# Hybrid decoder layer on 8 cores: when the first weights are asked for, where the second rope table lies, and the order of the first slot

## The chip, the cores and the metric

The kernel runs on 8 NeuronCores of one Trainium2 chip, each with its own prompt of 2048 tokens and 16 of the 128 samples. All cores run the same program and nothing passes between them. The metric is device time in microseconds (us) of the slowest core.

## What is computed

One layer of a decoder trunk. The model width is 1024, the sequence 2048:

```
h = rmsnorm(x, g_mix) * (1 + scale_m) + shift_m        # six modulations = silu(c) @ w_ada + b_ada
q, k, v, g_ret, x_lru, g_lru = split(h @ w_in)         # six parts of 512 columns
o  = retention(rotary(q), rotary(k), v)                # 4 heads of 128, chunks of 128 tokens, state carried
hl = rg_lru(causal_conv4(x_lru))                       # gated recurrence over the 2048 tokens
x  = x + gate_m * (concat(silu(g_ret)*norm(o), hl*gelu(g_lru)) @ w_out)
h  = rmsnorm(x, g_ffn) * (1 + scale_f) + shift_f
x  = x + gate_f * ((gelu(causal_conv3(h @ w_up_conv)) * (h @ w_up_gate)) @ w_down)
y  = rmsnorm(x, g_final)
```

The samples go through the same layer, one token each, from given states. The retention, recurrence and convolution states are outputs too.

## The kernel before, in words

The five engines run programs written out by hand (`pe_program`, `act_program`, `dve_program`, `pool_program`, `sp_program`); each engine takes its instructions in the order in which they stand, and they wait for each other by counted semaphores (`full5`: TensorE has filled PSUM bank 5; `free5`: it has been read). There are three parts.

The prologue. SyncE (SP) asks for the small inputs, the first four token tiles of x (`xe0` to `xe3`, L359), the first rope table (`tab`, L360), the fifth tile of x (`xt`, L393), the mask, the samples' x (`xsT`, L364) and the samples' states. A 512 KB load of SP takes rows of 4 KB, one to each of 128 partitions. GpSimd (POOL) waits until the four tiles of x have landed, then asks for weights on its own DMA queue, converted from f32 to bf16 on the way: four blocks of w_ada (`wada0` to `wada3`, 1 MB each as written, 2 MB as read), `win0`, `win1`, the small `wr` and `wi`, `win4`, `win5`, `win2`, `win3`, later two more w_ada blocks and w_out. TensorE makes the modulations of each w_ada block (`pe_ada`, L564), and with a broadcast matmul a row of shifts or of scales (`pe_row`, L572), which ScalarE copies to `sh_row` and `gs_row`. VectorE then scales the four tiles (`dve_scale`, L1258) and adds the shift (L1229), TensorE transposes them (`pe_x`, L586), ScalarE copies the result to `hT0`.

16 slots, one for each tile T of 128 tokens. A slot has q and k (`pe_qk`, L594), the rotary step on VectorE (`dve_rope`, L1288 to L1292, which reads `tab`), the transpose of q and k (`pe_qkT`, L716), the LRU projections (`pe_L1`, L606: bank 2 from `win4`, bank 3 from `win5`), their convolution (`dve_conv`, L1344), the transpose of tile T+4, v and the gate (`vg`, also L594, from `win2` and `win3`), scores (L666), and in the next slot the gates (L615, L617), output and state (L677, L683) of the tile before. Slot 0 also takes q, k and the LRU projection of tile 1. The table of the next tile is asked for by SP when the rotary step has read the old one (`rot`, L413), since there is one buffer `tab`. Sample work is put at fixed slots (`pe_bg`, `dve_bg`, `pool_bg`): the sum of squares of the samples (`ss1`, L724) in slot 1, their norm (`dve_s_norm`, L1498 to L1503) in slot 2.

The FFN, four stages of 512 tokens, bound by TensorE. The change leaves it as it is.

The two lines that set when POOL asks for the first weights:

```
    for T in range(4):
        e.wait_ge(xsem(S, T), 16)
```

Of the kernel before, what the change touches and what calls it, by code (L numbers as in the profile page):

```python
# [597 lines left out]
def pe_L1(e, B, S, F, i):  # L598
    s, c = divmod(i, 4)
    hT = B["hT%d" % (s % 2)]  # L600
    e.wait_ge(S["free5"], F.up("5", "x", 4 * s + 3))
    for j, bank in ((4, "2"), (5, "3")):
        e.wait_ge(S["d_win%d" % j], 16)
        pe_fill(e, S, F, bank, "L1", i)
        for kc in range(8):
            m = e.matmul(B["ps" + bank][:, :], B["win%d" % j][:, kc, cols(c)], hT[:, kc, :], start=kc == 0, stop=kc == 7)  # L606
        m.then_inc(S["full" + bank], 1)
# [124 lines left out]
def pe_bg(e, B, S, F, tau):  # L732
# [3 lines left out]
    if tau == 1:  # L736
        e.wait_ge(S["cst"], 1)
        e.wait_ge(S["s_sq"], 1)
        pe_sum(e, B, S, F, "3", "ss1", B["s_sq"])
# [1371 lines left out]
```

## Time and profile before

| what | value |
|---|---|
| three runs | 964.6, 964.68, 1066.43 us; median 964.68 us |
| profiled execution, its own time | 964.82 us |
| its span (core 3, the slowest) | 962.9 us, so 1.9 us lie around it |
| cores 0 to 7, span | 954.6, 951.5, 961.2, 962.9, 951.4, 956.6, 951.1, 955.4 us |
| TensorE busy | 854.6 us, 89% of the span |
| VectorE, ScalarE, GpSimd busy | 566.9, 428.2, 284.4 us |
| DMA busy share, in tenths, first ten of 40 slices of 24 us | 8 9 9 9 8 6 4 4 7 4 |
| chain that ended last | TensorE 72%, VectorE 11%, DMA 7%, issue 6% |

The busy shares are means over the whole span. The change touches only the first tenth of it, so the stretch from 0 to about 120 us has to be read by itself. Times in the text are us from the start of the span. A DMA queue's row gives its packets, the megabytes written and the time that its packets took as a share of the 16 DMA engines' time; q0 is POOL's queue, q1 SP's. A load of 512 KB is 144 packets (128 rows, and one small one for each engine).

### The profile page before, as it was taken

What the parts mean: (1) busy time and instruction counts of PE and PEld (TensorE: products, weight loads), DVE (VectorE), ACT (ScalarE), POOL (GpSimd) and SP (SyncE); (2) the same over time, 40 slices, a digit from 0 to 9 for tenths busy, and PEclk for the clock granted to TensorE, in tenths of its full rate; (3) what the DMA queues carried; (4) which work ended last, traced back from release to release, by engine and by line L of the source; (5) the groups of instructions that cost most, each with busy time, mean ns of one, the idle gap of its engine ahead of it and who ended that gap; (6) DMA issues with size and microseconds to landing.
All of it is one profiled execution on the core that took longest, in us unless ns stands there. A gap on an engine that the chain in (4) does not pass through costs nothing.

```text
span 962.9 us, 16208 instructions; the slowest of 8 cores (951.1 to 962.9 us)
## 1 busy us (share of the span) xinstructions
PE 854.6 (89%) x5244; PEld 426.5 (44%) x5244; DVE 566.9 (59%) x1001; ACT 428.2 (44%) x719; POOL 284.4 (30%) x400
## 2 busy tenths in 40 slices
PE   0457788999888889999999889999999999999996
PEld 0433454454444444444445554444444444444442
DVE  0063698878888687675464422576426763366643
ACT  3023779778586475572233312344324433243310
POOL 3121656545457454361114022011231103300000
PEclk9997899999899998888889889999999999999999
DMA  8999864474535365699999943310152002330002
GB/s 190 173 179 184 151 163 89 94 164 138 118 107 132 73 171 153 171 172 145 198 243 179 169 101 66 88 44 1 28 132 83 25 1 67 87 103 29 1 28 83
DMA packets 51906, 108.94 MB, mean 113 GB/s; under 512 B 10336, under 2 KB 20208, under 8 KB 50544
## 3 DMA queue, kind: packets, MB, share of 16 engines
q0 software_dynamic: 19920, 53.22, 34.6%
q1 hardware_dynamic: 31904, 54.68, 17.6%
q8 instruction: 45, 0.74, 0.3%
q14 instruction: 37, 0.30, 0.1%
HBM read 124.60 MB, written 21.82 MB: 152 GB/s over the span
## 4 chain that ended last, share of the span: by engine, by line
PE 72%; DVE 11%; DMA 7%; issue 6%; POOL 2%; ACT 1%; DVEq 0%; SPq 0%; POOLq 0%; ACTq 0%
PE ps L842 16%; PE ps L846 16%; PE ps L874 14%; PE ps L594 9%; PE ps L707 6%; DMA sb_wada<-w_ada 3%; PE ps L606 2%; PE ps L788 2%; DMA sb_tab<-c_rope 1%; DVE sb_m L1288 1%; DVE sb_rot L1292 1%; DMA sb_xe<-xp 1%; PE ps L586 1%; PE ps L929 1%; PE ps L572 1%
## 5 line engine op out<-in xcount | busy, mean ns | idle before, releaser
L842 PE MATMUL ps<-sb_hT,sb_wc 128*128 128x512 bf16 x704 | 172.3, 389 | 1.2 <-DVE sb_ac L1561 1.2
L846 PE MATMUL ps<-sb_hT,sb_wg 128*128 128x512 bf16 x704 | 172.1, 389 | 0.0
L1561 DVE SCALAR_TENSOR_TENSOR sb_ac<-ps,sb_vfm,sb_ac 128x511 f32<-128x511 f32 (+1 forms) x176 | 131.8, 749 | 56.0 <-ACT sb_ac L1137 39.4
L594 PE MATMUL ps<-sb_win,sb_hT 128*128 128x512 bf16 x512 | 129.6, 411 | 9.5 <-DVE sb_m L1290 5.2
L846 PEld LDWEIGHTS ps<-sb_hT,sb_wg 128*128 128x128 bf16 x704 | 69.8, 100 | 88.0 <-issue 20.2
L842 PEld LDWEIGHTS ps<-sb_hT,sb_wc 128*128 128x128 bf16 x704 | 69.9, 100 | 87.1 <-issue 19.8
L1136 ACT ACTIVATE sb_ucar<-ps 128x2 f32<-128x2 f32 x88 | 15.2, 172 | 200.0 <-PE ps L842 199.8
L874 PE MATMUL ps<-sb_wdn_hi,sb_aT 128*128 128x512 bf16 x448 | 103.0, 382 | 0.0
L1597 DVE TENSOR_TENSOR sb_yt<-ps,sb_gate_f 128x512 f32<-128x512 f32 x32 | 21.8, 690 | 109.8 <-PE ps L874 61.9
L1760 POOL TENSOR_TENSOR sb_h<-sb_xt,sb_sh_row 128x1024 bf16<-128x1024 f32 x28 | 68.7, 2454 | 58.6 <-DVE sb_xt L1258 43.3
L594 PEld LDWEIGHTS ps<-sb_win,sb_hT 128*128 128x128 bf16 x512 | 51.6, 104 | 77.7 <-issue 38.6
L1137 ACT ACTIVATE sb_ac<-ps,sb_vfm 128x512 f32<-128x512 f32 x88 | 68.1, 773 | 0.2 <-issue 0.2
L874 PEld LDWEIGHTS ps<-sb_wdn_hi,sb_aT 128*128 128x128 bf16 x448 | 44.1, 99 | 53.5 <-issue 1.6
L606 PE MATMUL ps<-sb_hT,sb_win 128*128 128x512 bf16 x256 | 60.7, 391 | 2.4 <-DMA sb_win<-w_in 2.4
L874 PE MATMUL ps<-sb_wdn_lo,sb_aT 128*128 128x512 bf16 x256 | 61.9, 386 | 0.5 <-DVE sb_s_xn L1633 0.5
L1571 DVE TENSOR_TENSOR sb_aT<-sb_ac,ps 128x512 bf16<-128x512 f32 x88 | 59.7, 678 | 1.6 <-ACT sb_ac L1143 1.6
L1143 ACT ACTIVATE sb_ac<-sb_ac 128x512 f32<-128x512 f32 x88 | 55.3, 629 | 7.8 <-DVE sb_ac L1561 7.8
L1964 POOL TENSOR_SCALAR sb_ms<-sb_ss 128x1 f32<-128x1 f32 x16 | 3.0, 186 | 173.6 <-ACT sb_junk L1191 149.3
L993 ACT ACTIVATE sb_hT<-ps 128x1024 bf16<-128x1024 bf16 x32 | 32.9, 1029 | 46.7 <-PE ps L586 44.7
L1191 ACT ACTIVATE sb_junk<-sb_yt 128x1024 bf16<-128x1024 f32 x13 | 13.7, 1057 | 85.4 <-DMA sb_yt<-x_scr 50.9
L1750 POOL TENSOR_SCALAR sb_ms<-sb_ss 128x1 f32<-128x1 f32 x32 | 7.8, 243 | 133.3 <-ACT sb_aT L988 69.9
L564 PE MATMUL ps<-sb_scT,sb_wada 128*128 128x17 bf16 x384 | 11.7, 172 | 36.2 <-DMA sb_wada<-w_ada 34.5
(252 smaller groups left out, 1302.5 us busy)
## 6 DMA issues: line engine op xcount, KB each, us to landing
sb_wada<-w_ada POOLq DMA_DIRECT2D x12, 1024.0 KB, 11.6
sb_tab<-c_rope SPq DMA_DIRECT2D x16, 512.0 KB, 7.3
sb_xt<-x_scr SPq DMA_DIRECT2D x16, 512.0 KB, 3.9
yp<-sb_yt SPq DMA_DIRECT2D x15, 512.0 KB, 4.8
sb_xt<-xp SPq DMA_DIRECT2D x12, 512.0 KB, 5.4
sb_win<-w_in POOLq DMA_DIRECT2D x6, 1024.0 KB, 48.2
sb_x1t<-xp POOLq DMA_DIRECT2D x12, 512.0 KB, 6.4
x_scr<-sb_x1t SPq DMA_DIRECT2D x12, 512.0 KB, 6.5
```

What stands on the lines that cost most here:

```text
L594: i = e.matmul(ps, hT[:, kc, cols(T % 4)], B["win%d" % j][:, kc, :], start=kc == 0, stop=kc == 7)
L606: m = e.matmul(B["ps" + bank][:, :], B["win%d" % j][:, kc, cols(c)], hT[:, kc, :], start=kc == 0, stop=kc == 7)
L707: i = e.matmul(B["ps" + bank][:, :], lhsT, B["wout"][:, kc, cols(cb, 512)], start=kc == 0, stop=kc == 7)
L842: i = e.matmul(B["ps" + bu][:, :], wc[:, c, kc, :], B["hT0"][:, kc, :], start=kc == 0, stop=kc == 7)
L846: i = e.matmul(B["ps" + bg][:, :], wg[:, c, kc, :], B["hT0"][:, kc, :], start=kc == 0, stop=kc == 7)
L874: i = e.matmul(B["ps" + bank][:, :], B["aT"][:, m, cols(t)], wdn(B, m)[:, cols(cb, 512)], start=m == order[0], stop=m == order[-1])
L993: e.activation(norm_out(B, T)[:, :, cols(T % 4)], B["ps5"][:, :].bitcast(BF16).rearrange("p (k t) -> p k t", k=8), AF.Copy).then_inc(S["fr ...
L1137: e.activation(B["ac%d" % (m % 3)][:], B["ps" + bu][:, :], AF.Identity, bias=B["vfm"][:, cfb + m:cfb + m + 1], scale=B["vfm"][:, cfw + m * ...
L1143: e.activation(B["ac%d" % ((m - 1) % 3)][:], B["ac%d" % ((m - 1) % 3)][:], AF.Gelu_apprx_tanh).then_inc(S["u_gelu"], 1)
L1561: i = e.scalar_tensor_tensor(ac[:, sh:512], B["ps" + bu][:, 0:512 - sh], B["vfm"][:, o:o + 1], ac[:, sh:512], ALU.mult, ALU.add)
L1571: e.tensor_tensor(B["aT"][:, m - 1, :], B["ac%d" % ((m - 1) % 3)][:], B["ps" + bg][:, :], ALU.mult).then_inc(S["free" + bg], 1)
L1760: e.tensor_tensor(B["h"][:], B["xt"][:], B["sh_row"][:], ALU.add).then_inc(S["hh"], 1)
```

## The change

1. POOL no longer waits for the four tiles of x; its twelve weight loads are issued first.
2. The table of tile 1 has a buffer of its own, `tab1` (where `gate_m` is written later), and SP asks for it behind `tab` in the prologue. Later tables still go to `tab`; that of tile 2 is asked for in slot 1.
3. Slot 0: on TensorE q and k of tile 1 come ahead of the second LRU half of tile 0 and of the transpose of q and k; `pe_x` of tile 4 ahead of both. ScalarE takes the square of tile 5 ahead of the v copy, and VectorE scales tile 5 at the end of its part of slot 0 and not at the beginning of slot 1.
4. The samples' norm moves to the prologue: the square of `xsT` on ScalarE stands ahead of the copies to `sh_row`, the sum on TensorE between the second and the third w_ada block, the norm on VectorE ahead of the scale of tile 4.
5. The last tile's transposed output keeps its bank (0) through a helper `ret_bank`; nothing moves there.

```diff
@@ sp_program
     e.dma_start(out=B["tab"][:], in_=G["c_rope"][cols(0)]).then_inc(S["d_tab"], 16)
+    e.dma_start(out=B["tab1"][:], in_=G["c_rope"][cols(1)]).then_inc(S["d_tab1"], 16)
@@ sp_slot
-    if tau + 1 < NT:
-        e.wait_ge(S["rot"], tau + 1)
+    if 1 <= tau < NT - 1:
+        e.wait_ge(S["rot"], tau + 1 if tau >= 2 else 1)
@@ pe_program
             pe_row(e, B, S, F, "23"[hb], ("sh", hb), hb, lambda k: B["modT"][:, 0, k, 16:17])
+            if hb == 1:
+                e.wait_ge(S["cst"], 1)
+                e.wait_ge(S["s_sq"], 1)
+                pe_sum(e, B, S, F, "7", "ss1", B["s_sq"])
@@ pe_L1
+def pe_L1_half(e, B, S, F, i, half):
     s, c = divmod(i, 4)
     hT = B["hT%d" % (s % 2)]
+    j, bank = ((4, "2"), (5, "3"))[half]
     e.wait_ge(S["free5"], F.up("5", "x", 4 * s + 3))
+    e.wait_ge(S["d_win%d" % j], 16)
+    pe_fill(e, S, F, bank, "L1", i)
+    for kc in range(8):
+        m = e.matmul(B["ps" + bank][:, :], B["win%d" % j][:, kc, cols(c)], hT[:, kc, :], start=kc == 0, stop=kc == 7)
+    m.then_inc(S["full" + bank], 1)
@@ pe_slot
-    if T != 1:
-        pe_L1(e, B, S, F, T)
-    pe_x(e, B, S, F, tau + 4)
-    pe_qkT(e, B, S, F, T)
     if T == 0:
+        pe_L1_half(e, B, S, F, 0, 0)
+        pe_x(e, B, S, F, 4)
         pe_qk(e, B, S, F, 1)
+        pe_L1_half(e, B, S, F, 0, 1)
+        pe_qkT(e, B, S, F, 0)
         pe_L1(e, B, S, F, 1)
+    else:
+        if T != 1:
+            pe_L1(e, B, S, F, T)
+        pe_x(e, B, S, F, tau + 4)
+        pe_qkT(e, B, S, F, T)
@@ act_program
     for T in range(4):
         act_square(e, B, S, F, T, B["he%d" % T][:])
+    e.wait_ge(S["d_xs"], 16)
+    e.activation(B["s_sq"][:], B["xsT"][:], AF.Square).then_inc(S["s_sq"], 1)
     for bank, half in (("2", 0), ("3", 1)):
         act_row(e, B, S, F, bank, "sh", half, B["sh_row"])
@@ act_slot
         act_L1(e, B, S, F, 1)
+        act_square(e, B, S, F, 5, B["h"][:])
-    if tau + 5 < NT + 4:
+    if 1 <= tau < NT - 1:
         act_square(e, B, S, F, tau + 5, B["h"][:])
@@ act_bg
     if tau in (2, 3):
+        e.wait_ge(S["rot"], 2)
         act_row(e, B, S, F, "3", "gm", tau - 2, B["gate_m"])
@@ dve_program
+        if hb == 1:
+            e.wait_ge(S["full7"], F.up("7", "ss1"))
+            e.tensor_scalar(B["s_ms"][:], B["ps7"][:, 0:NS], 1.0 / D, EPS, ALU.mult, ALU.add).then_inc(S["free7"], 1)
...
+    e.wait_ge(S["s_rs"], 1)
+    dve_s_norm(e, B, S, "xsT", 0, "g_mix", c).then_inc(S["s_h"], 1)
     for tau in range(NT):
@@ dve_slot
-    dve_scale(e, B, S, F, tau + 4)
     if T != 1:
+        dve_scale(e, B, S, F, tau + 4)
         dve_rope(e, B, S, F, T)
...
     if T == 0:
         dve_rope(e, B, S, F, 1)
         dve_conv(e, B, S, F, 1, c)
+        dve_scale(e, B, S, F, 5)
@@ pool_program
-    for T in range(4):
-        e.wait_ge(xsem(S, T), 16)
     for hb in range(4):
         pool_load_ada(e, G, B, S, F, hb)
...
     for T in range(4):
         pool_rr(e, B, S, F, T, c)
+    e.wait_ge(S["free7"], F.up("7", "ss1"))
+    e.tensor_tensor(B["s_rs"][:], B["s_ms"][:], B["nhalf"][:], ALU.pow).then_inc(S["s_rs"], 1)
```

TensorE before, in the prologue, from the second w_ada block on. In this and the following pieces `sb_wada` 198, 170, 137, 138 are the w_ada blocks 0 to 3; `sb_win` 105, 106, 107, 108, 109, 110 are `win0`, `win1`, `win4`, `win5`, `win2`, `win3`; `sb_rot_149` is tile 0's.

```order
L564 MATMUL ps<-sb_scT,sb_wada_170 128x17 x32
L572 MATMUL ps<-sb_ident,sb_modT 128x128 x4
L564 MATMUL ps<-sb_scT,sb_wada_137 128x17 x32
L572 MATMUL ps<-sb_ident,sb_gsm 128x128 x4
L564 MATMUL ps<-sb_scT,sb_wada_138 128x17 x32
```

TensorE before, in slot 0, from the first LRU half of tile 0 to the v of tile 0:

```order
L606 MATMUL ps<-sb_hT_143,sb_win_107 128x512 x8
L606 MATMUL ps<-sb_hT_143,sb_win_108 128x512 x8
L586 MATMUL ps<-sb_identb,sb_h 128x128 x8
L716 MATMUL ps<-sb_identb,sb_rot_149 128x128 x8
L594 MATMUL ps<-sb_win_105,sb_hT_143 128x512 x8
L594 MATMUL ps<-sb_win_106,sb_hT_143 128x512 x8
L606 MATMUL ps<-sb_hT_143,sb_win_107 128x512 x8
L606 MATMUL ps<-sb_hT_143,sb_win_108 128x512 x8
L594 MATMUL ps<-sb_win_109,sb_hT_143 128x512 x8
```

TensorE in the changed kernel, the same place of the prologue, with its own line numbers (L574 is L564 of before, L582 L572, L744 L724, L596 L586, L604 L594, L621 L606, L736 L716).

```order
L574 MATMUL ps<-sb_scT,sb_wada_170 128x17 x32
L582 MATMUL ps<-sb_ident,sb_modT 128x128 x4
L744 MATMUL ps<-sb_s_sq,sb_ones 128x16 x8
L574 MATMUL ps<-sb_scT,sb_wada_137 128x17 x32
L582 MATMUL ps<-sb_ident,sb_gsm 128x128 x4
L574 MATMUL ps<-sb_scT,sb_wada_138 128x17 x32
```

TensorE in the changed kernel, the same place of slot 0:

```order
L621 MATMUL ps<-sb_hT_143,sb_win_107 128x512 x8
L596 MATMUL ps<-sb_identb,sb_h 128x128 x8
L604 MATMUL ps<-sb_win_105,sb_hT_143 128x512 x8
L604 MATMUL ps<-sb_win_106,sb_hT_143 128x512 x8
L621 MATMUL ps<-sb_hT_143,sb_win_108 128x512 x8
L736 MATMUL ps<-sb_identb,sb_rot_149 128x128 x8
L621 MATMUL ps<-sb_hT_143,sb_win_107 128x512 x8
L621 MATMUL ps<-sb_hT_143,sb_win_108 128x512 x8
L604 MATMUL ps<-sb_win_109,sb_hT_143 128x512 x8
```

The sum over the samples' squares now stands between the w_ada blocks 1 and 2, and q and k of tile 1 stand ahead of what needs `win5`.

SP in the changed kernel, the loads on its queue up to the samples' x (`sb_tab_178` is `tab1`); before, the row of `sb_tab_178` is not there.

```order
L364 DMA sb_xe_158<-xp 128x1024
L364 DMA sb_xe_160<-xp 128x1024
L364 DMA sb_xe_162<-xp 128x1024
L364 DMA sb_xe_164<-xp 128x1024
L365 DMA sb_tab<-c_rope 128x1024
L366 DMA sb_tab_178<-c_rope 128x1024
L399 DMA sb_xt<-xp 128x1024
L369 DMA sb_maskT<-c_maskT 128x128
L370 DMA sb_xsT<-xsT 128x128
```

The samples' x is the ninth load of this row, with eight ahead of it on the queue.

## Rows read from the trace of the kernel before

**Rows 1.** Timeline of POOL at the start: start us, us, engine line op.

```profile
1.23 0.12 POOL L1701 MEMSET sb_nhalf<- 128x16 f32 x1
14.59 2.35 POOL L1737 DMA_DIRECT2D sb_wada<-w_ada  x4 [13.25 <-DMA sb_xe<-xp]
```

**Rows 2.** Chain that ended last, in order of time: start us, us, what.

```profile
50.30 1.30 DVE sb_xe L1258
...
70.78 13.78 DMA sb_tab<-c_rope
84.72 1.23 DVE sb_m L1288
...
100.35 1.01 PE ps L586 x8
...
114.44 1.22 DVE sb_m L1288
```

**Rows 3.** DMA queues at the start, stretches 4:10 (SP alone), 19:20 (POOL).

```profile
q1 hardware_dynamic: 427, 1.24, 91.8%
...
q0 software_dynamic: 19, 0.16, 104.4%
```

**Rows 4.** DMA queues, one queue alone: stretches 26:36 and 10:14.

```profile
q0 software_dynamic: 227, 1.73, 102.3%
...
q1 hardware_dynamic: 416, 1.51, 105.2%
```

**Rows 5.** DMA queues, both loaded: stretches 69:83, 105:110, 440:446.

```profile
q0 software_dynamic: 268, 1.94, 80.3%
q1 hardware_dynamic: 263, 1.00, 21.4%
...
q0 software_dynamic: 192, 0.39, 58.3%
q1 hardware_dynamic: 186, 0.70, 42.7%
...
q0 software_dynamic: 327, 0.66, 99.6%
q1 hardware_dynamic: 326, 0.06, 9.4%
```

**Rows 6.** SP's queue in 64:86 and 68:69; DMA issues at 7.2 and 64.3: KB, us to landing.

```profile
q1 hardware_dynamic: 288, 1.05, 14.6%
...
q1 hardware_dynamic: 9, 0.04, 14.5%
...
sb_xsT<-xsT SPq DMA_DIRECT2D x1, 64.0 KB, 10.0
...
sb_xt<-xp SPq DMA_DIRECT2D x1, 512.0 KB, 12.8
```

**Rows 7.** Timeline of TensorE: start us, us, engine line op.

```profile
38.56 1.01 PE L564 MATMUL ps<-sb_scT,sb_wada 128*128 128x17 bf16 x32 [2.53 <-DMA sb_wada<-w_ada]
40.43 2.05 PE L572 MATMUL ps<-sb_ident,sb_gsm 128*128 128x128 f32 x8 [0.87 <-DVE sb_gsm L1223]
45.51 1.01 PE L564 MATMUL ps<-sb_scT,sb_wada 128*128 128x17 bf16 x32 [3.04 <-DMA sb_wada<-w_ada]
...
75.16 3.62 PE L594 MATMUL ps<-sb_win,sb_hT 128*128 128x512 bf16 x16
...
108.14 1.94 PE L724 MATMUL ps<-sb_s_sq,sb_ones 128*128 128x16 f32 x16
```

**Rows 8.** Timeline of VectorE, ScalarE and POOL in slots 0 and 1.

```profile
73.40 0.15 DVE L1348 COPY sb_xcar<-ps 128x3 f32<-128x3 f32 x1
88.39 2.45 DVE L1344 SCALAR_TENSOR_TENSOR sb_xc<-ps,sb_vfm,sb_xc 128x511 f32<-128x511 f32 x3
...
93.91 1.05 ACT L988 ACTIVATE sb_h<-sb_xt 128x1024 bf16<-128x1024 f32 x1
...
61.83 2.35 POOL L1760 TENSOR_TENSOR sb_h<-sb_xt,sb_sh_row 128x1024 bf16<-128x1024 f32 x1 [7.30 <-DVE sb_xt L1258]
```

More of the change, by code:

```diff
@@ L262, in allocate @@
     at(gm, "gate_f", [128, D])
+    at(gm, "tab1", [128, 2, 8, 64])
     xt = gm + 4096
@@ L348, in out_banks, with ret_bank @@
     return LAST_BANKS[n % 3], LAST_BANKS[(n + 1) % 3]
+def ret_bank(T):
+    return "0" if T == NT - 1 else "6"
 def sp_program(e, G, B, S, F):
@@ L598, in pe_L1 @@
 def pe_L1(e, B, S, F, i):
+    for half in range(2):
+        pe_L1_half(e, B, S, F, i, half)
+def pe_L1_half(e, B, S, F, i, half):
     s, c = divmod(i, 4)
     hT = B["hT%d" % (s % 2)]
+    j, bank = ((4, "2"), (5, "3"))[half]
     e.wait_ge(S["free5"], F.up("5", "x", 4 * s + 3))
[L602 to L607, printed above, removed]
+    e.wait_ge(S["d_win%d" % j], 16)
[3 more added lines that the diff above has]
+    m.then_inc(S["full" + bank], 1)
 def pe_L2(e, B, S, F, i):
@@ L642, in pe_slot @@
     if tau >= 2:
-        pe_retT(e, B, S, F, tau - 2, "6")
+        pe_retT(e, B, S, F, tau - 2, ret_bank(tau - 2))
     pe_bg(e, B, S, F, tau)
@@ L698, in pe_O @@
     s, t = divmod(T, 4)
-    retb = "0" if T == NT - 1 else "6"
+    retb = ret_bank(T)
     e.wait_ge(S["free" + retb], F.up(retb, "retT", T))
@@ L735, in pe_bg @@
         pe_ada(e, B, S, F, ADA_SLOT[tau])
[L736 to L739, printed above, removed]
     if tau in (2, 3):
@@ L965, in act_program @@
         act_x(e, B, S, F, T)
-    e.wait_ge(S["d_xs"], 16)
-    e.activation(B["s_sq"][:], B["xsT"][:], AF.Square).then_inc(S["s_sq"], 1)
     for tau in range(NT):
@@ L1071, in act_slot @@
     e.activation(B["sg%d" % (T % 2)][:], B["ps1"][:, :], AF.Tanh, scale=0.5).then_inc(S["tg"], 1)
-    if tau + 5 < NT + 4:
+    if 1 <= tau < NT - 1:
         act_square(e, B, S, F, tau + 5, B["h"][:])
     if tau >= 2:
-        act_catr(e, B, S, F, tau - 2, "6")
+        act_catr(e, B, S, F, tau - 2, ret_bank(tau - 2))
     act_bg(e, B, S, F, tau, c)
@@ L1280, in dve_rope @@
     e.wait_ge(S["full01"], F.up("01", "qk", T))
-    e.wait_ge(S["d_tab"], 16 * (T + 1))
+    if T == 1:
+        e.wait_ge(S["d_tab1"], 16)
+    else:
+        e.wait_ge(S["d_tab"], 16 * max(T, 1))
+    tab = B["tab1"] if T == 1 else B["tab"]
     if T >= 1:
@@ L1286, in dve_rope @@
     m2 = B["m2"][:, :].rearrange("p (h t d) -> p h t d", h=8, t=2)
-    cos, sin = B["tab"][:, 0], B["tab"][:, 1]
+    cos, sin = tab[:, 0], tab[:, 1]
     e.tensor_tensor(m1, v, cos.unsqueeze(2).broadcast_to([128, 8, 2, 64]), ALU.mult)
@@ L1379, in dve_ret @@
     if t >= 2:
-        e.wait_ge(S["full6"], F.up("6", "retT", t - 2))
+        e.wait_ge(S["full" + ret_bank(t - 2)], F.up(ret_bank(t - 2), "retT", t - 2))
     e.tensor_tensor(B["ret%d" % (t % 2)][:], B["gn"][:], B["sg%d" % (t % 2)][:], ALU.mult).then_inc(S["ret"], 1)
@@ L1429, in dve_bg @@
         e.scalar_tensor_tensor(B["gsf"][:], B["modT"][:, 4, :, 16], 1.0, V(B, "g_ffn"), ALU.add, ALU.mult).then_inc(S["gsf"], 1)
-    if tau == 1:
-        e.wait_ge(S["full3"], F.up("3", "ss1"))
-        e.tensor_scalar(B["s_ms"][:], B["ps3"][:, 0:NS], 1.0 / D, EPS, ALU.mult, ALU.add).then_inc(S["free3"], 1)
-    if tau == 2:
-        e.wait_ge(S["s_rs"], 1)
-        dve_s_norm(e, B, S, "xsT", 0, "g_mix", c).then_inc(S["s_h"], 1)
     if tau == 8:
```

5 lines of the change are left out of this document (1 added, 4 removed).

## The prediction

> **What bounds the kernel now.** I began with the page's slices of DMA share (in the table above): the 16 DMA engines are nearly full in the first four, so the kernel's first 100 us are not those of the rest. The timeline of POOL shows why its weights start late: 13.25 us of waiting for x [rows 1]. The chain of waits in order of time comes second. Its long links at the start are DMA: TensorE waits for each w_ada block, for the last until 45.5 [rows 7], and 13.8 us go by for the second rope table, from 70.8 to 84.6 [rows 2]. Around them lies compute: the first scale at 50.30, the second rotary step at 84.72, the transposes of tile 5 at 100.35, the rotary step of tile 2 at 114.44 [rows 2]. From there on each slot hangs on the one before and the FFN on the last slot, and no transfer has a fixed time to catch, so a shift of the rotary step of tile 2 is a shift of the end.
>
> The third view is the DMA queues in short stretches, and it decides. POOL's queue alone moves 227 packets in 10 us, 22.7 per us, of 8 KB written; SP's alone 416 in 4 us, 104 per us, of 4 KB [rows 4]. When both have work they take turns packet by packet: 268 against 263 in 14 us, 192 against 186 in 5 us, and, where SP's packets are a few bytes each, still 327 against 326 in 6 us [rows 5]. So beside POOL's weights SP's queue gets 263/14 = 18.8 packets per us and not 104, and a load of rows of 512 bytes costs as many turns as one of 4 KB. Tile 5 took 12.8 us to land that way; it and `tab`, which followed it, were 288 packets, 144 each [rows 6].
>
> **The weights at once.** This is not a gain of 13 us. The bytes that must land before `wada3` are the same, plus 512 KB for `tab1`; only gaps between transfers can be filled. What changes is who waits. Before, SP's loads had the engines to themselves: `xsT`, asked for at 7.2, landed 10.0 us later [rows 6]. Now weights run beside them. POOL's first load was issued at 14.59 and its packets reached their normal rate in the stretch that begins at 19, 4.4 us later [rows 1, 3]; now it is issued at about 1.35, when POOL's constants are set [rows 1], so the normal rate begins at about 5.75. Up to `xsT`, SP's queue has nine loads (four tiles, `tab`, `tab1`, `xt`, mask, `xsT`), at 144 packets each 1296. I estimate that the small loads ahead of them are through at 4.9; at the 71 packets per us that SP's queue moved alone in 4:10 [rows 3] about 60 have gone by 5.75, which leaves 1236 turns. The first 864 meet the 864 packets of `wada0` to `wada3`, `win0` and `win1`: at 18.96 per us (the mean of the two counts of 69:83) 45.6 us, so until 51.3. The next 288 meet the small `wr` and `wi`: 84 of them are 4 KB, at the 38 per us of 105:110 [rows 5] 2.2 us, the others cheaper, together 4.5, so until 55.8. The last 84 meet `win4`; by POOL's own 22.7 per us, with small turns between, 21 per us: 4 us. `xsT` lands at about L = 60.
>
> The Trainium skill (DMA: Bandwidth & Descriptors, section "Issuing engines are not separate DMA queues") says that transfers issued from several engines run on the same 16 DMA engines and interleave, and that issuing from more of them saves only issue time. The turns of rows 5 agree, and by that rule a head start in asking brings no bandwidth, only the filled gaps.
>
> **The samples' norm in the prologue.** This is where the late `xsT` is paid. ScalarE's square of `xsT` now stands ahead of the copies to `sh_row`, and TensorE's sum, in order, ahead of the w_ada blocks 2 and 3; behind them queue the rows of scales, and for those wait VectorE's scale of tile 0 and all the rest. The weights of the blocks will have landed by then, so it is a pure wait. From L: the square and the step to TensorE 0.6 us, the sum 1.94 [rows 7], so block 2 begins at L + 2.5. From the start of block 2 to the end of its row took 42.48 - 38.56 = 3.9, from the start of block 3 to the first scale 50.30 - 45.51 = 4.8 [rows 2, 7]. The first scale comes at L + 11.2 = 71.2 against 50.30: **+20.9 us**. The norm's four small VectorE instructions lie beside q and k of tile 0, which VectorE awaits anyway (at nothing). POOL's power waits for the sum too, but what it holds back (block 4 and on) is queued behind `win3` in the rings and is not late.
>
> **Second table and order of slot 0.** Counted from the first scale. Before, rotary step 0 ended at +20.5, step 1 began at +34.4, the transposes of tile 5 at +50.05 [rows 2]. Now `tab1` is in place with room to spare (it lands ahead of `xsT`), as are all of win0 to win3 by about 83. TensorE: first LRU half, tile 4, then q and k of tile 1 from the moment step 0 has read the bank, ahead of its last instruction (+19.3), 3.62 us [rows 7], until +22.9. VectorE still has tile 0's convolution, which ended at 73.55, +23.2 [rows 8]. Step 1 starts at +23.3. Gain 11.1. What is late next: TensorE does half an LRU projection, a transpose and a whole LRU projection until +29.2 (1.8, 0.9, 3.6), ScalarE its copies, the square of tile 5 (1.05 and its read, from rows 8) until +31.1, POOL's two small steps until +32.1. VectorE's second convolution (2.45) ends at +31.9, so the square decides. Scale 1.28, POOL's shift 2.35 [rows 8], and tile 5's transposes start at +36.2. Against +50.05 that is **-13.9 us** (11.1 at the rotary step, 2.8 from the earlier square and scale, which before stood behind v and the gate).
>
> **Slots 1 and 2.** The sum of 1.94 us [rows 7] leaves TensorE's slot 1, and tile 6 is asked for earlier, from a queue that is emptying. Then the chain over ScalarE's tanh, VectorE and the scale of tile 6 gives the rotary step of tile 2 11.8 us after tile 5's transposes, against 114.44 - 100.35 = 14.1 [rows 2]: -2.3. In slot 2 the norm's four instructions leave VectorE, but q and k of tile 3 would be ready only 0.7 us before the step that waits behind them: -0.7 by estimate, between nothing and the 1.94 that TensorE gains a slot earlier. Together **-3.0**. The extra waits on `rot` ahead of `gate_m`, and the helper for the bank, cost nothing: both conditions are long met.
>
> **Sum.** 20.9 - 13.9 - 3.0 = +4.0 us on the profiled execution's 964.82 (span 962.9 and 1.9 around it; the median of the runs is 964.68, the same within 0.14): **968.8 us**. The least sure term is L. From below: POOL's rate comes only at 7.0 (80 packets more for SP) and the two small loads cost no turns, so 868 turns remain, 45.8 us, L = 53 and 961.8. From above: no head start, so all 1296 turns from 5.75, and the first 864 at 16.6 per us, tile 5's own rate (its first packets came in 68:69, it landed at 77.1, 144 in 8.7 [rows 6]): 52.0 + 4.5 + 6.9, L = 69 and 977.8. I take 60, from the rows with most packets. No change comes out at L = 56.
>
> **Rivals.** (a) SP's loads are served ahead. For it: at the start SP's descriptors stand first in the rings, and POOL's needed 4.4 us. Against: both queues keep rings for the same engines, and rows 5 show no favour in three stretches. Then `xsT` is there by 20, `wada3` lands at about 4 + 9.7 (seven loads of 144 at 104 per us) + 1.5 (small ones) + 25.5 (four at 6.4) = 40.7, and `win3` at 40.7 + 38.1 (six at 6.35) + 2.4 + 1.4 (tile 5) = 82.6. The gate's half of v and g then ends at 84.4, tile 5's transposes start at 85.5, not at +36.2: -14.9 - 3.0, so **947 us**. It would end 1.9% faster, the weights' bandwidth taking the place of the table wait.
>
> (b) Slower: the wait for `xsT` is longer than turns say, since each of the nine loads costs tile 5's 8.7 us from first to last packet, with about 8 us given back beside the small `wr` and `wi`: L = 5.75 + 78.3 - 8 = 76, 16 us more: **985 us**. For it: tile 5 did cost that [rows 6]. Against: over 69:83 both loads went at 18.8 [rows 5]. The wait outweighs the gains from L = 56 on, and passes 2% at L = 75.3.
>
> (c) Turns are not even where both rings are full from the start: SP gets two packets for each of POOL's. For it: rows 5 show one or two loads of SP at a time, and here nine lie ready. Against: two lay ready in 70.8 to 77, and nothing changed. One POOL packet (0.70 us on its engine, 16/22.7) and two of SP's (0.15 each, 16/104) are 1.0 us, so 32 of SP's packets per us; the last 372 go at least as fast: L = 5.75 + 1236/32 = 44.5, **953 us**.
>
> **How the numbers follow.** The forecast (L from 53 to 69) has 0.68, rival (a) 0.12, (b) 0.10, (c) 0.10. The likeliest case's own range is 961.8 to 977.8. The range of 8 in 10 takes in (c) and the way to (b), and ends short of (a): 950 to 981. Faster by over 2% needs 945.5, beyond (a), where it could end if its sum is 1.5 us too high: 0.04. Slower by over 2% needs 984.0: half of (b), 0.05. Within 2%, which is about what a measurement of this kernel can tell from no change: 0.91.
>
> **What would show it.** In the trace after: q0 and q1 with equal packet counts from about 6 to 50 us; ScalarE's square of `xsT` waiting for its DMA, starting at 60 and ending ahead of both `sh_row` copies; TensorE's third w_ada block waiting for that sum and not for its weights; no wait for a table; step 1 23.3 us behind the first scale and tile 5's transposes 36.2. The forecast is wrong if SP's queue moves over 30 packets per us beside 8 KB weights, if `xsT` lands before 50, or if slot 0 waits for `win2`, `win3` or tile 5.

## The result, and the profile after

The changed kernel takes **983.2 us** (983.0 to 983.4) against 964.7 of the kernel before: ratio 1.018, 95% interval 1.013 to 1.023. It is 18.5 us slower; on which side of 2% that lies, the interval leaves open. The prediction had 968.8, a range of 950 to 981, and 5% on slower by over 2%: the direction was right, and the size, with the range, was wrong. (Here and below a time is the median of the executions in which no half of the chip ran at a lower clock throughout; with the others, up to 1098 us, counted in, the first experiment's is the 963.91 that a later expectation names.) A second measurement gave 984.0 and 1.021 (1.014 to 1.028).

The profiled execution took 983.37 us, its span is 981.5 on core 0; the other cores have 975.8 to 980.8. The page's slices, to be read against the DMA slices in the table of before: the first three slices of TensorE (73.6 us) are nearly empty while the DMA engines are full, and behind the fourth all but two of its slices are busy for seven tenths or more.

```profile
span 981.5 us, 16221 instructions; the slowest of 8 cores (975.8 to 981.5 us)
PE   2005888999979898999995979999999999999996
DMA  9999654655353465569999983410043101431002
```

The two queues in stretches of the changed kernel: 5:14 and 14:46, then 60:73 (packets, MB, share). These answer to [rows 5].

```profile
q0 software_dynamic: 171, 1.27, 90.3%
q1 hardware_dynamic: 172, 0.18, 7.4%
...
q0 software_dynamic: 577, 4.20, 80.6%
q1 hardware_dynamic: 576, 2.10, 21.1%
...
q0 software_dynamic: 294, 2.15, 97.6%
q1 hardware_dynamic: 294, 0.12, 5.3%
```

POOL's and SP's packets go one for one, whatever SP's packets hold: in 60:73 they bring 0.12 MB in 294 turns, 22.6 per us; in 14:46, with 4 KB rows, 18.0 per us. A turn is a single packet and not a whole load's share: taken in the order of their starts, the count of POOL's packets less that of SP's stays between -7 and 4 through all of 14:46. What ScalarE waited for at the start (start us, us, engine line op) puts dates to it:

```profile
14.31 0.31 ACT L972 ACTIVATE sb_identb<-sb_ident 128x128 bf16<-128x128 f32 x1 [7.89 <-DMA sb_ident<-c_ident]
22.31 1.06 ACT L1004 ACTIVATE sb_he<-sb_xe 128x1024 bf16<-128x1024 f32 x1 [7.69 <-DMA sb_xe<-xp]
...
46.20 1.06 ACT L1004 ACTIVATE sb_he<-sb_xe 128x1024 bf16<-128x1024 f32 x1 [7.03 <-DMA sb_xe<-xp]
...
73.67 0.31 ACT L976 ACTIVATE sb_s_sq<-sb_xsT 128x128 f32<-128x128 f32 x1 [26.32 <-DMA sb_xsT<-xsT]
```

The identity matrix is there at 14.3, the four tiles of x come 8 us apart until 46.2, the samples' x at 73.7. The chain that ended last then reads as the prediction drew it, only later than [rows 2] by more than it said (start us, us, what):

```profile
73.67 0.32 ACT sb_s_sq L976
74.13 3.57 PE ps L744 x16
...
86.08 1.30 DVE sb_xe L1281
...
103.50 1.23 DVE sb_m L1315
```

TensorE's own rows confirm who waits: it stands idle for the sum, and the third w_ada block behind it finds its weights in place.

```profile
74.13 3.57 PE L744 MATMUL ps<-sb_s_sq,sb_ones 128*128 128x16 f32 x16 [49.11 <-ACT sb_s_sq L976]
77.53 1.01 PE L574 MATMUL ps<-sb_scT,sb_wada 128*128 128x17 bf16 x32
```

**Where the 18.5 us are.** I read the same marks on every core of each trace; the table has their means over the eight cores in us (between the two runs of the changed kernel the first scale differs by 3.0 and "slots" by 4.5). "Behind" is counted from the first scale, the first instruction of `dve_scale` (L1258 before, L1281 after); "slots" is the start of the FFN less the rotary step of tile 8; "FFN" is from its first matmul to the end of the span; last come the time and the slowest profiled span.

| kernel | square of xsT | first scale | rotary 1 behind | rotary 2 | rotary 3 | slots | FFN | time | span |
|---|---|---|---|---|---|---|---|---|---|
| before | 61.4 | 48.9 | 34.5 | 63.6 | 83.8 | 196.8 | 530.9 | 964.7 | 962.9 |
| after | 73.1 | 85.5 | 23.1 | 50.0 | 67.3 | 195.5 | 534.9 | 983.2 | 981.5 |
| e1_w_behind_x | 19.6 | 51.0 | 23.1 | 58.2 | 77.4 | 195.7 | 534.5 | 960.5 | 958.5 |
| e2_xs_first | 54.1 | 66.5 | 23.4 | 51.0 | 68.0 | 195.3 | 533.4 | 965.2 | 960.4 |
| e3_norm_in_slots | 73.0 | 55.4 | 24.1 | 54.3 | 77.0 | 195.5 | 533.4 | 964.7 | 960.2 |
| e4_before_w_at_once | 66.8 | 54.4 | 35.4 | 65.0 | 86.6 | 194.3 | 534.2 | 970.1 | 967.6 |
| e5_before_again | 61.0 | 48.5 | 34.9 | 64.4 | 84.7 | 197.9 | 532.9 | 965.6 | 963.6 |
| e6_mask_behind_xs | 64.4 | 76.8 | 23.3 | 50.3 | 67.2 | 196.6 | 534.0 | 977.7 | 978.0 |
| e7_order_back | 70.3 | 82.7 | 25.3 | 52.6 | 69.5 | 201.0 | 532.6 | 984.7 | 982.6 |
| e8_w_behind_two | 14.9 | 49.7 | 23.3 | 56.0 | 74.7 | 200.4 | 532.1 | 958.9 | 960.0 |
| e9_table_order_alone | 62.5 | 50.0 | 23.3 | 54.5 | 76.4 | 202.3 | 531.8 | 959.3 | 958.3 |
| e10_table_alone | 62.3 | 49.8 | 30.8 | 57.8 | 79.4 | 197.4 | 533.7 | 963.8 | 963.1 |
| e11_two_norm_in_slots | 61.9 | 49.4 | 23.1 | 54.9 | 76.7 | 199.4 | 531.7 | 958.2 | 954.4 |
| e12_after_again | 70.1 | 82.5 | 23.4 | 50.4 | 67.4 | 200.0 | 534.0 | 984.0 | 980.7 |

The first scale is 36.6 us later (prediction: 20.9), and from there to the rotary step of tile 3 the kernel is 16.5 us quicker (prediction: 13.9 + 3.0 = 16.9). Net that is 20.1 at rotary step 3. In the mean over the cores the span grew by 22.9 (955.6 to 978.5): the 20.1, 4.0 in the FFN, less 1.3 in the slots. The slowest core's grew by 18.6 (962.9 to 981.5), since before it lay 7.3 above the mean, at a lower clock (see the last section), and after 3.0.

### The profile page after: what moved, and what is told of

Read it like the earlier page. It is cut to its first block, busy times and chain, and to the rows that moved or that the text cites. A ratio compares the mean times of both kernels' runs of the same rounds, so it can differ in the third digit from the quotient of the medians.

```text
span 981.5 us, 16221 instructions; the slowest of 8 cores (975.8 to 981.5 us)
## 1 busy us (share of the span) xinstructions
PE 838.4 (85%) x5244; PEld 422.7 (43%) x5244; DVE 562.6 (57%) x1001; ACT 426.9 (43%) x719; POOL 282.4 (29%) x400
## 3 DMA queue, kind: packets, MB, share of 16 engines
q0 software_dynamic: 19920, 53.22, 34.9%
q1 hardware_dynamic: 31904, 54.68, 17.3%
## 4 chain that ended last, share of the span: by engine, by line
PE 61%; DMA 16%; DVE 9%; issue 6%; POOL 3%; another core or an unknown queue 3%; ACT 1%; DVEq 0%; SPq 0%; POOLq 0%; ACTq 0%
PE ps L890 16%; PE ps L858 12%; PE ps L862 12%; PE ps L604 7%; DMA sb_wg<-w_upg 5%; DMA sb_xe<-xp 4%; PE ps L727 3%; DMA sb_xr<-xp 3%; PE ps L621 2%; DMA sb_s_S<-st_ret 2%; PE ps L804 2%; DVE sb_m L1315 1%; DMA x_scr<-sb_xr 1%; DVE sb_xc L1371 1%
## 5 line engine op out<-in xcount | busy, mean ns | idle before, releaser
L858 PE MATMUL ps<-sb_hT,sb_wc 128*128 128x512 bf16 x704 | 169.3, 384 | 12.4 <-DMA sb_wg<-w_upg 12.4
L862 PE MATMUL ps<-sb_hT,sb_wg 128*128 128x512 bf16 x704 | 167.4, 381 | 0.0
L604 PE MATMUL ps<-sb_win,sb_hT 128*128 128x512 bf16 x512 | 127.9, 406 | 5.8 <-DVE sb_sg L1443 4.6
L604 PEld LDWEIGHTS ps<-sb_win,sb_hT 128*128 128x128 bf16 x512 | 51.2, 103 | 73.1 <-issue 27.2
L621 PE MATMUL ps<-sb_hT,sb_win 128*128 128x512 bf16 x256 | 58.7, 382 | 0.0
L1009 ACT ACTIVATE sb_hT<-ps 128x1024 bf16<-128x1024 bf16 x32 | 32.9, 1029 | 45.9 <-PE ps L596 43.9
L1209 ACT ACTIVATE sb_junk<-sb_yt 128x1024 bf16<-128x1024 f32 x13 | 13.7, 1056 | 82.0 <-DMA sb_yt<-x_scr 47.6
L744 PE MATMUL ps<-sb_s_sq,sb_ones 128*128 128x16 f32 x48 | 7.3, 296 | 49.1 <-ACT sb_s_sq L976 49.1
```

Of the source, the lines that this page charges most:

```text
L604: i = e.matmul(ps, hT[:, kc, cols(T % 4)], B["win%d" % j][:, kc, :], start=kc == 0, stop=kc == 7)
L858: i = e.matmul(B["ps" + bu][:, :], wc[:, c, kc, :], B["hT0"][:, kc, :], start=kc == 0, stop=kc == 7)
L862: i = e.matmul(B["ps" + bg][:, :], wg[:, c, kc, :], B["hT0"][:, kc, :], start=kc == 0, stop=kc == 7)
L1009: e.activation(norm_out(B, T)[:, :, cols(T % 4)], B["ps5"][:, :].bitcast(BF16).rearrange("p (k t) -> p k t", k=8), AF.Copy).then_inc(S["fr ...
```

## The experiments

Behind each time stands the ratio to runs of the kernel before on the same chip, with its 95% interval. Rows are those of core 0 where no other is named; marks are means over the cores, as in the table.

**Weights behind x again.** All else as changed:

```diff
     e.memset(B["nhalf"][:], -0.5).then_inc(S["cst"], 1)
+    for T in range(4):
+        e.wait_ge(xsem(S, T), 16)
     for hb in range(4):
```

> The changed kernel with one part undone: POOL again waits for the four tiles of x ahead of its first weights. Theory (SP's loads and POOL's weights take turns packet by packet, so that the samples' x lands at 73.6 us and TensorE's sum, moved ahead of the third w_ada block, waits for it): with SP's queue alone until 14 us the samples' x lands at about 18.6 (one table of 1.4 us more than before), the sum is hidden behind the third block's transfer, the first scale comes at about 52, and the table and the order of slot 0 give their gain as far as win3 (landing at about 86) allows: tile 5's transposes at about 89, the end about 11 us earlier than before, 950 to 958 us. Rival (the table's place, the order of slot 0 or the norm's new place costs by itself): still above 970.

Measured: 960.5 (0.993, 0.988 to 0.999). With the rest of the change in place this one wait is worth some 23 us. But the number lies above what I expected. The samples' x is there at 19.6 and no longer waited for, rotary step 1 comes at 23.1, 11.4 less than before, and by rotary step 2 only 5.4 of them are left (58.2 against 63.6). TensorE's rows in slot 0 say where they went:

```profile
81.80 1.89 PE L604 MATMUL ps<-sb_win,sb_hT 128*128 128x512 bf16 x8 [2.14 <-DMA sb_win<-w_in]
87.87 3.25 PE L604 MATMUL ps<-sb_win,sb_hT 128*128 128x512 bf16 x8 [4.19 <-DMA sb_win<-w_in]
```

These are v and the gate of tile 0, waiting for `win2` and `win3`. The table wait had hidden the weights' own date.

**The samples' x asked for early**, right behind the small `vfm`, all else as changed:

```diff
     e.dma_start(out=B["vfm"][:], in_=G["vfm"]).then_inc(S["d_vfm"], 16)
+    e.dma_start(out=B["xsT"][:], in_=G["xsT"]).then_inc(S["d_xs"], 16)
```

> The changed kernel with one line moved: SP asks for the samples' x as its third load and no longer behind mask, tables and x. Theory: the sum's wait goes, but the turns stay, so tile 3 lands at about 54 and not at 14; ScalarE's squares stand ahead of the shift rows, so the first scale comes at about 62 (86.1 now), 24 us earlier: 957 to 964 us. Rival (interleaving by itself, late weights and not the one wait, costs the time): the weights then bind, and it stays above 975.

Measured: 965.2 (1.000, 0.997 to 1.002): 18 us less than the changed kernel by the place of one 64 KB load, and a little above what I expected. The square stands behind those of the four tiles, and the fourth tile lands at 52.7, as expected, with no wait left for the samples' x itself. But the first scale comes at 66.5 and not at 62: it is 12.4 behind the square, as in the changed kernel, where I had allowed 8. The run also prices a small load: with this one ahead of them, the identity matrix came at 21.1 instead of 14.3 and the fourth tile at 53.0 instead of 46.4, 6.7 to 6.8 us later.

```profile
52.67 1.06 ACT L1004 ACTIVATE sb_he<-sb_xe 128x1024 bf16<-128x1024 f32 x1 [7.03 <-DMA sb_xe<-xp]
...
53.72 0.29 ACT L976 ACTIVATE sb_s_sq<-sb_xsT 128x128 f32<-128x128 f32 x1
```

**The samples' norm back in slots 1 and 2**, weights still asked for at once:

```diff
@@ pe_program
-                pe_sum(e, B, S, F, "7", "ss1", B["s_sq"])
@@ pe_bg
+    if tau == 1:
+        e.wait_ge(S["cst"], 1)
+        e.wait_ge(S["s_sq"], 1)
+        pe_sum(e, B, S, F, "3", "ss1", B["s_sq"])
```

> The changed kernel with the samples' norm put back into the end of the prologue and the slots 1 and 2; weights at once, second table and the order of slot 0 stay. Theory: tile 3 lands at 46 as now, the first scale at about 54, ScalarE then waits for the samples' x until 73.6 only ahead of slot 0's copies (about 1 us), tile 5's transposes at about 92, 953 to 961 us. Rival as for the run with the samples' x asked for early: above 975.

Measured: 964.7 (0.999, 0.996 to 1.002), above the range. `xsT` still lands at 73.0, and nobody on the path waits for it. So neither the early weights nor the norm's place costs 18 us alone; the pair does. What the expectation missed stands in the chain of core 0: from 70.13 on it waits 19.96 us for the load of tile 5 of x, whose transposes begin at 96.75 and not at 92.

```profile
70.13 19.96 DMA sb_xt<-xp
...
96.75 1.01 PE ps L592 x8
```

The first scale is at 55.4, not at before's 48.9: it waits for the rows of shifts, which ScalarE copies only behind the square of the fourth tile.

```profile
49.50 2.05 PE L578 MATMUL ps<-sb_ident,sb_gsm 128*128 128x128 f32 x8 [17.96 <-ACT sb_sh_row L995]
```

**Only the wait removed** from the kernel before:

```diff
-    for T in range(4):
-        e.wait_ge(xsem(S, T), 16)
```

> The kernel before with only the wait of POOL for x taken out. Theory: turns between the queues delay tile 3 to about 46, so the first scale moves from 50.3 to about 54 and the second table still costs its 13.8 us: 966 to 972 us, slower than before by some 4 us. Rival (weights asked for earlier arrive earlier and that is a gain): 958 or less.

Measured: 970.1 (1.004, 1.002 to 1.006), as expected. The early weights alone lose 5.5 us at the first scale (54.4 against 48.9) and gain nothing that lasts: rotary step 3 comes 2.8 later behind it as well. The fourth tile is squared at 45.9 and not at 13.6, and the rows of shifts stand behind it.

**The kernel before once more**, as a control for the FFN:

> The unchanged kernel before, as a control for the last part of the program. In the changed kernel and in all four kernels so far the stretch from the first matmul of the FFN to the end is 532 to 538 us long and TensorE waits there once for 9 to 16 us for a block of up-gate weights; in the first profile of the kernel before it is 529 to 532.5 us, with waits of 8 to 10 us. If the changes lengthen it, this run shows 529 to 532.5 again. Rival: it differs from run to run whatever the kernel, and this run shows 532 to 536 with waits of 10 to 15 us. Time 963 to 967 either way.

Measured: 965.6, one execution. The FFN's stretch is 530.0 to 537.4 on its cores, 532.9 in the mean. The rival holds: the 4 us by which the FFN of the changed kernel's first profile is longer lie within what the same kernel shows from run to run. I give them to no part of the change.

**The mask behind the samples' x**, all else as changed, to weigh one small load:

```diff
-    e.dma_start(out=B["maskT"][:], in_=G["c_maskT"]).then_inc(S["d_mask"], 16)
     e.dma_start(out=B["xsT"][:], in_=G["xsT"]).then_inc(S["d_xs"], 16)
+    e.dma_start(out=B["maskT"][:], in_=G["c_maskT"]).then_inc(S["d_mask"], 16)
```

> The changed kernel with the load of the mask (64 KB, rows of 512 bytes) asked for behind the samples' x and not ahead of it. Theory, one turn for each packet whatever its size: the samples' x lands 144 turns earlier, 144/20 = 7 us, ScalarE's square of it starts at 66.5 instead of 73.7 and the time falls by 7, to 975 to 977.5. Rival, the load costs by its bytes: 64 KB are under 0.5 us, and the time stays at 982 to 984.

Measured: 977.7 (1.011, 1.009 to 1.013), where the changed kernel has 983.2 and 984.0 in its two measurements (1.018 and 1.021): 5.5 to 6.3 less, and 0.2 above the range. On the same chip the next experiment, with the prologue of the changed kernel, has the square at 70.3; here it came at 64.4, 5.9 earlier. Counted from the square of the fourth tile, which the edit doesn't touch, it is 19.3 here and 25.4 to 26.8 in the three runs with the mask ahead. At 22.6 turns per us 144 turns are 6.4. The rival by bytes is out: 64 KB cost 6 to 7 us.

**The order of slot 0 undone**, second table, early weights and norm kept:

```diff
@@ pe_slot
-        pe_L1_half(e, B, S, F, 0, 0)
-        pe_x(e, B, S, F, 4)
-        pe_qk(e, B, S, F, 1)
-        pe_L1_half(e, B, S, F, 0, 1)
-        pe_qkT(e, B, S, F, 0)
+        pe_L1(e, B, S, F, 0)
+        pe_x(e, B, S, F, 4)
+        pe_qkT(e, B, S, F, 0)
+        pe_qk(e, B, S, F, 1)
```

(the square and the scale of tile 5 go back as well)

> The changed kernel with the order of slot 0 as before (second table, early weights and norm in the prologue stay). Theory: with the table in place the new order is worth about 1 us at the rotary step of tile 1 (23.95 becomes 25) and 2 to 3 at the transposes of tile 5 (36.7 becomes 39 to 40 behind the first scale): 985.5 to 988. Rival: once the table is there the order is worth nothing, 982 to 984.

Measured: 984.7 (1.020, 1.018 to 1.022) beside 984.0 for the changed kernel: the difference can't be told by time. The marks can: rotary step 1 at 25.3 and not 23.4, rotary step 3 at 69.5 and not 67.4. The order is worth 1.8 us at step 1, where I had expected about 1, and 2.1 at step 3; the time came below the range of 985.5 to 988. Most of the 16.5 is the table.

**Weights when two tiles are there**, the samples' x right behind the four tiles:

```diff
+    for T in range(2):
+        e.wait_ge(xsem(S, T), 16)
     for hb in range(4):
@@ sp_program
+    e.dma_start(out=B["xsT"][:], in_=G["xsT"]).then_inc(S["d_xs"], 16)
     e.dma_start(out=B["tab"][:], in_=G["c_rope"][cols(0)]).then_inc(S["d_tab"], 16)
```

> The changed kernel, but POOL waits for the first two tiles of x before it asks for weights, and the samples' x is asked for right behind the four tiles of x. Theory: the weights are what bounds the first 90 us; they start about 4 us earlier than behind all four tiles, in the gap of 4.4 us in which POOL's queue comes up, and neither x nor the samples' x is late: first scale at 46 to 48, 958 to 962. Rival: the last two tiles and the samples' x fall among the weights and come by turns, 15 to 20 us late, and TensorE waits for the samples again: 966 or more.

Measured: 958.9 (0.993, 0.990 to 0.995), in the range. The fourth tile is squared at 12.96 and the samples' x at 14.01, neither late:

```profile
12.96 1.06 ACT L1004 ACTIVATE sb_he<-sb_xe 128x1024 bf16<-128x1024 f32 x1 [0.89 <-DMA sb_xe<-xp]
...
14.01 0.29 ACT L976 ACTIVATE sb_s_sq<-sb_xsT 128x128 f32<-128x128 f32 x1
```

The gain at its source is not what I expected, though, so the range was met in part by luck: the first scale came 1.3 us earlier than with the weights behind all four tiles (49.7 against 51.0) and not 4. Rotary step 3 followed 2.7 sooner behind it.

**Table and order alone**, weights behind x and norm in slots 1 and 2 as in the kernel before:

```diff
+    e.dma_start(out=B["tab1"][:], in_=G["c_rope"][cols(1)]).then_inc(S["d_tab1"], 16)
@@ pe_slot
     if T == 0:
         pe_L1_half(e, B, S, F, 0, 0)
         pe_x(e, B, S, F, 4)
         pe_qk(e, B, S, F, 1)
...
```

> The kernel before with the second table and the order of slot 0 only: weights asked for behind x, the samples' norm in slots 1 and 2. Compared with the same kernel that has the norm in the prologue (963.91, ratio to before 0.993). Theory: as long as the last w_in blocks (win2, win3) land at 80 to 88, they set when v and the gate of tile 0 are made, and what the norm frees in slots 1 and 2 brings little: first scale at 50 to 51, rotary step of tile 3 at 77 behind it, 962 to 966. Rival, the norm's 3 us of the prediction hold here too: 966 to 969, no faster than before.

Measured: 959.3 (0.992, 0.989 to 0.995), and not slower than with the norm in the prologue (0.993). The norm's move brings nothing that shows here; the rival is out. The marks are those expected (first scale 50.0, rotary step 3 at 76.4); why the time came below the range is not shown.

Four kernels that all have the second table and the new order now differ in two things only. With neither, this one, 959.3; with the norm in the prologue alone 960.5; with the early weights alone 964.7; with both 983.2. By itself the norm's place costs 1 us, within the noise, and the early request 5; together they cost 24.

**The table alone** (the order as before):

```diff
+    e.dma_start(out=B["tab1"][:], in_=G["c_rope"][cols(1)]).then_inc(S["d_tab1"], 16)
...
@@ dve_rope
-    e.wait_ge(S["d_tab"], 16 * (T + 1))
+    if T == 1:
+        e.wait_ge(S["d_tab1"], 16)
+    else:
+        e.wait_ge(S["d_tab"], 16 * max(T, 1))
```

> The kernel before with the second table's own buffer and nothing else. Theory: the rotary step of tile 1 comes at 25 behind the first scale and not at 34.5, but v and the gate wait for win2 and win3 as they land at 80 to 88, so that rotary step 3 comes only 4 to 6 us earlier (78 to 80 behind the first scale, 83.8 before): 960 to 964. Rival: what the table wait cost comes off in full, 10 us: 954 to 957.

Measured: 963.8 (0.995, 0.992 to 0.999). Rotary step 1 came at 30.8 and not 25, since q and k of tile 1 stand behind the second LRU half, which here waits for `win5`:

```profile
71.99 3.57 PE L608 MATMUL ps<-sb_hT,sb_win 128*128 128x512 bf16 x8 [4.51 <-DMA sb_win<-w_in]
```

That is what the new order is for: it takes q and k of tile 1 ahead of that wait (23.3). Rotary step 3 gained 4.4, as expected; the 10 us of the rival are out.

**The best of both**: weights behind two tiles with the samples' x early (the eighth experiment) and the norm in the slots (the third); its edit is those two together.

> Second table and order of slot 0, weights asked for when two tiles of x are there, the samples' x asked for right behind the four tiles, and the samples' norm in slots 1 and 2 as in the kernel before. Theory: the earlier weights bring 3 to 4 us on the kernel with table and order alone (959.26), the place of the norm nothing: 955 to 959. Rival: what bounds is the same with the norm in the prologue, and the weights' earlier start is lost in turns with the last tiles of x: 959 to 962.

Measured: 958.2 (0.995, 0.992 to 0.997). That is within the theory's range, but its 3 to 4 us are not there: rotary step 3 came only 0.3 us earlier than with table and order alone, as the rival had it. These three, the eighth, the ninth and this one, beat both kernels, and their intervals overlap: which of them is best is not settled. They take 959 +- 1 against 965 to 966 of the kernel before on their chips, some 25 us less than the changed kernel.

**The changed kernel again:**

> The changed kernel unchanged, as a control in the same call: does the place of the samples' x (73.7 us in its first profile, 70.3 with the order of slot 0 undone, where nothing in the prologue differs) vary from run to run, and how much of the difference to the kernel before lies in the slots? The square of the samples' x at 70 to 74, first scale 12.4 behind it, rotary step of tile 3 67.3 behind that, time 980 to 984. Rival: the 3.4 us between 73.7 and 70.3 belong to the order of slot 0, and the square comes at 73 to 74 again.

Measured: 984.0 (1.021, 1.014 to 1.028), the square at 70.1 as with the old order. The rival is out: the 3 us between 73.1 and 70.1 are the run's, not the order's.

## Why the prediction was wrong, step by step

**The date of the samples' x (L) was the step that failed.** The mechanism held: turns packet by packet, a pure wait of ScalarE and TensorE, everything behind it shifted. The prediction put L at 60, with bounds of 53 and 69; the profiled core measured 73.7. Nearly all of the 13.7 us had been lost before the fourth tile. By the prediction's own terms that tile lands at 5.75 + 516/18.96 = 33.0; it came at 46.2. Three terms make these 13.2 us:

- "The small loads ahead of them are through at 4.9." The identity matrix, in place by 6.7 in the kernel before, was there at 14.3. This is 9.4 us, more than the whole of the others.
- The head start of 60 packets before POOL's rate comes up, 60/18.96 less 0.85 us: 2.3. It didn't exist. POOL's first load was issued at 1.64; 16 of its packets ran already in 3:4, SP's moved 52 in it, none in the next, and from 5 on the two took turns.
- The rate, 576 packets in 31.9 us, 18.06 per us and not 18.96: 1.5.

From the fourth tile to the samples' x it took 27.5 us; the prediction's terms give 27.0. POOL's two packet rows at the start, stretches 3:4 and 5:6, are those on which the onset should have been judged:

```profile
q0 software_dynamic: 16, 0.13, 232.5%
q1 hardware_dynamic: 52, 0.03, 9.3%
...
q0 software_dynamic: 16, 0.13, 81.3%
q1 hardware_dynamic: 15, 0.01, 3.8%
```

I had read 4.4 us from [rows 1, 3], where POOL's queue came up from 14.59; that was when it reached its normal rate, and packets beforehand were overlooked. I then gave the small loads to the time before the onset, though [rows 5] showed that packets of a few bytes cost a turn like any other. (The lower bound has a slip besides: 1.25 us more of SP alone at 71 packets per us are 89 packets and not 80, which makes it 52 and not 53.) By the prediction's own rule the 144 packets of the identity matrix are turns too: 1440 from 5.0 on, 45.6 + 4.5 + 13.7 us, L = 69 and a time of about 978.

**From L to the first scale** 12.4 us and not 11.2: the sum took 3.57 us against the 1.94 of [rows 7]. In the experiment with the weights behind x it took 3.43 (core 6). The rows of the eight 128x128 transposes, and then of two stretches (us, busy time of PE, PEld, DVE, ACT, POOL, granted clock, DMA share, GB/s), tell why:

```profile
89.04 1.01 PE L596 MATMUL ps<-sb_identb,sb_he 128*128 128x128 bf16 x8 [3.83 <-DVE sb_he L1250]
...
104.89 0.61 PE L596 MATMUL ps<-sb_identb,sb_h 128*128 128x128 bf16 x8
...
122.82 1.01 PE L596 MATMUL ps<-sb_identb,sb_h 128*128 128x128 bf16 x8 [1.46 <-POOL sb_h L1782]
...
104.00:105.60 1.60, 1.50 (x13) 0.82 (x11) 1.60 (x3) 0.45 (x1) 0.00 (x0) 1.00 1.09 151
122.70:126.00 3.30, 3.18 (x20) 2.30 (x21) 0.80 (x2) 3.12 (x5) 2.51 (x7) 0.50 0.47 135
```

At a granted clock of 1.00 (2.4 GHz) they take 0.61 us, at 0.50 (1.2 GHz) 1.01, and in the prologue 1.01 too. So by its durations TensorE ran the prologue at the lower level; it had been idle for 49.11 us when the sum began, and the 1.94 was read where the clock was 1.00. That is worked out from the durations: for the prologue itself the trace has no clock entry, the first begins at 102.1, and the 1.00 that a view prints ahead of it is no reading.

**Second table and order of slot 0**: on the profiled core rotary step 1 came 23.95 behind the first scale (predicted 23.3), the transposes of tile 5 36.74 (predicted 36.2). Right, within 0.7. But this was right for a reason that the prediction didn't price: with the first scale at 86 all weights had landed. With the first scale at 50 the same edits gain 7.4 by rotary step 3 (table and order alone), because `win2` and `win3` end at 80 to 88. They are not the only such date: with the norm in the slots and the first scale at 55.4, TensorE waits 0.1 us for them in the mean over the cores and the gain is still 6.8, since the load of tile 5 of x is then in the chain for 19.96 us, as shown there. With the first scale at 66.5 (the samples' x asked for early) rotary step 3 comes at 68.0, nearly the whole gain. The terms were added as though independent; the 13.9 us were to be had, or nearly, only behind a first scale that was some 18 us late or more.

**Slots 1 and 2**: the prediction had -2.3 and -0.7. On the profiled core rotary step 2 came 14.1 behind tile 5's transposes, as before: nothing gained in slot 1. Slot 2 gained 2.9 in the mean over the cores (20.2 to 17.3). The sum was about right by two errors. A collision moved. VectorE's scale of tile 6 took 3.09 us and not 1.28, while its last rotary instruction of tile 2, 3.83 before, took 1.23. POOL and VectorE of the kernel before (core 3), then of the changed one:

```profile
112.06 3.23 POOL L1857 TENSOR_TENSOR sb_s_rs<-sb_s_ms,sb_nhalf 128x16 f32<-128x16 f32 x1
115.25 0.85 POOL L1737 DMA_DIRECT2D sb_wada<-w_ada  x1
116.12 1.28 POOL L1811 TENSOR_TENSOR sb_catl<-sb_xc,sb_gl 128x512 bf16<-128x512 f32 x1
117.35 2.35 POOL L1760 TENSOR_TENSOR sb_h<-sb_xt,sb_sh_row 128x1024 bf16<-128x1024 f32 x1
...
112.44 1.28 DVE L1258 SCALAR_TENSOR_TENSOR sb_xt<-sb_xt,sb_rstd,sb_gs_row 128x1024 f32<-128x1024 f32 x1
...
116.96 3.83 DVE L1292 TENSOR_TENSOR sb_rot<-sb_m,sb_m 128x1024 bf16<-128x1024 f32 x1
```

```profile
133.78 0.84 POOL L1759 DMA_DIRECT2D sb_wada<-w_ada  x1
134.65 1.29 POOL L1833 TENSOR_TENSOR sb_catl<-sb_xc,sb_gl 128x512 bf16<-128x512 f32 x1
...
133.94 3.09 DVE L1281 SCALAR_TENSOR_TENSOR sb_xt<-sb_xt,sb_rstd,sb_gs_row 128x1024 f32<-128x1024 f32 x1 [0.85 <-POOL sb_rstd L1774]
...
139.46 1.23 DVE L1319 TENSOR_TENSOR sb_rot<-sb_m,sb_m 128x1024 bf16<-128x1024 f32 x1
```

The norm's power (3.23 us) had kept POOL's next two instructions back until the scale was over. With it gone they run beside the scale, just ahead of the rotary step. The experiments bear it out: with the norm in the prologue and the weights behind x the scale takes 3.09, with the norm in the slots 1.28, and the last rotary instruction 4.3 to 4.5 (slowest cores).

**The rivals.** (a), SP's loads served ahead, and (c), two for one, are refuted by equal counts in every stretch from 5 to 73 us. (b) had the right size, 985, for a reason that wasn't so: its 8.7 us per load for all nine loads. The four tiles took 8.0 each, and what was missing was the small loads' share. The range ended short of (b), on the side on which the onset, the small loads and the rate all erred together. The extra waits and the helper for the bank cost nothing that shows.

## What to carry to other kernels

Before a transfer is moved ahead of others, count what must land first in turns of the queue and not in bytes: beside a full queue of large packets, a small load costs as much as a large one, and an early instruction of an engine that runs in order should not wait for the last of a queue. When a wait is taken away, look up when the next thing that the same work needs will land (here `win2` and `win3`), and don't add the gain of one edit to the loss of another that moves its start. And ask of every instruction taken off an engine what will now run beside its neighbours.
